# A two-block transformer kernel: the first weight unit behind fresh features is multiplied tile by tile for both of its outputs, and four waits are moved

### Which function is being tuned?

```python
def reference(x, mem, ...):
    x = first_block(x, mem, ...)      # gated mLSTM + pooling mixer, norm, cross attention, norm, grouped top-2 experts, norm
    return second_block(x, c_2, ...)

def second_block(x, c, ...):
    x = x + _grid_pos_embed(rows, D_MODEL)
    m_l = split(silu(c) @ mod_w + mod_b, 6)
    hl = _modulate(x, m_l[0], m_l[1])                 # layer norm, times (1 + scale), plus shift
    yl = _hyena(hl, ...)
    x = _ln_affine(DEEPNORM_ALPHA_2 * x + (1.0 + m_l[2]) * yl, ln_g[0], ln_b[0])
    hl = _modulate(x, m_l[3], m_l[4])
    return _ln_affine(DEEPNORM_ALPHA_2 * x + (1.0 + m_l[5]) * _expert_choice_moe(hl, ...), ln_g[1], ln_b[1])

def _hyena(h, ...):
    u = _centred_conv3(h @ w_in + b_in, conv_w, conv_b)     # 1024 -> 3072
    v, x1, x2 = split(u, 3)
    z = x1 * long_conv(v, 0)                                # rfft, times a filter's spectrum, irfft
    z = x2 * long_conv(z, 1)
    return z @ w_out + b_out                                # 1024 -> 1024
```

### What does the change do?

It does five things. (1) The first loads of x and of the first weight unit are cut into halves and smaller and interleaved, and each half of the unit is split by itself; ScalarE's first table is loaded ahead of the first arrival. (2) In `project` the first unit behind fresh features runs over the tiles k outside and the two outputs inside, in two banks. (3) VectorE's norm can make the low part of tile k-2 behind its product for tile k (used for x1 and h2). (4) In the third norm ScalarE normalises the rows of tile t+1 before it empties those of t, VectorE empties three of the eight half tiles, and TensorE takes the means of the first three tiles ahead of the last. (5) At the convolutions' end the output projection no longer waits for the last update before its first unit, but behind it, and one weight split moves into the loop's second-last chunk.

```diff
-            for half in range(2):
-                sp.dma_start(x[:, 4 * half:4 * half + 4, :], ins["x"][:, 4 * half:4 * half + 4, :]).then_inc(s_x[half], 16)
-            load(ins["stream"][BASE["in"]])
+            half = UNIT // 2
+            sp.dma_start(x[:, 0:2, :], ins["x"][:, 0:2, :]).then_inc(s_x[0], 16)
+            sp.dma_start(ring[:, 0, 0:half], ins["stream"][BASE["in"]][:, 0:half]).then_inc(s_first, 16)
+            sp.dma_start(x[:, 2:4, :], ins["x"][:, 2:4, :]).then_inc(s_x[1], 16)
+            sp.dma_start(ring[:, 0, half:UNIT], ins["stream"][BASE["in"]][:, half:UNIT]).then_inc(arrived[0], 16)
...
+            sp.dma_start(x[:, 4:8, :], ins["x"][:, 4:8, :]).then_inc(s_x[2], 16)
@@ TensorE: project
+            def project(units, high, low, b, n=S, fresh=0, halves=False, then=lambda u: None):
                 for u in range(units):
+                    if u == 0 and fresh:
+                        w = split_unit(not halves)
+                        o = [begin(b), begin_next(b)]
+                        for k in range(KD):
+                            if halves and k == 0:
+                                pe.wait_ge(s_fwlo, 1)
+                            if halves and k == KD // 2:
+                                pe.wait_ge(s_wlo, low_parts.n)
+                            if k < fresh:
+                                tiles_split[0] += 1
+                                pe.wait_ge(s_flo, tiles_split[0])
+                            for j in range(2):
+                                at = slice(COLS * k + P * j, COLS * k + P * j + P)
+                                product(o[j][:, 0:n], [w_[:, at] for w_ in w], [high[:, k, :], low[:, k, :]],
+                                        k == 0, k == KD - 1, b)
+                        used()
+                        then(u)
+                        continue
@@ TensorE: third norm
+            for t in range(ST - 1):
+                rows_turned(t)
+            means_o = begin(bk_d)
+            tile_means(0)
+            rows_turned(ST - 1)
+            for t in range(1, ST):
+                tile_means(t)
@@ TensorE: behind the convolutions
-            pe.wait_ge(s_ie, 2 * CHUNKS)
...
+            def inverse_emptied(u):
+
+                if u == 0:
+                    pe.wait_ge(s_ie, 2 * CHUNKS)
+
+            project(4, f_high, z_low, bk_a, fresh=KD, then=inverse_emptied)
@@ ScalarE: third norm
+            normal_rows(0)
+            for t in range(2):
+                normal_rows(t + 1)
                 for half in range(2):
+                    bk.emptied.inc(rows_out(t, half))
+            normal_rows(ST - 1)
+            bk.filled.n += 2
+            step.inc(rows_out(ST - 1, 0))
...
+            act.wait_ge(s_rowe, 3)
+            bk.emptied.inc(act.activation(tiny[0:1, 0, 7:8], zero[0:1, :], ACT.Copy), 4)
             split()
@@ ScalarE: convolutions
+                    if i == CHUNKS - 2:
+                        split()
+                    if i == CHUNKS:
+                        act.wait_ge(s_tf, 2 * CHUNKS)
+                        split()
                     if order:
...
-                if i == CHUNKS - 1:
-                    split()
-                    act.wait_ge(s_tf, 2 * CHUNKS)
-                    split()
@@ VectorE: layer_norm
-                for k in range(KD):
-                    tt(cen[:, k, :], cen[:, k, :], o, ALU.mult).then_inc(s_lnm, 1)
-                let_go(o)
+                for k in range(KD + 2):
+                    if k < KD:
+                        tt(cen[:, k, :], cen[:, k, :], o, ALU.mult).then_inc(s_lnm, 1)
+                    if k == KD - 1:
+                        let_go(o)
+                    if k >= 2 and low_out is not None:
+                        low_out(k - 2)
@@ VectorE: third norm
+            def rows_out(t, half):
+
+                dve.wait_ge(s_ma, ROWS_BACK + 2 * t + half + 1)
+                o = psum[:, (2 * t + half) % 4, :]
+                for n in range(4):
+                    k = 4 * half + n
+                    ins_ = ts(x[:, k, P * t:P * t + P], o[:, P * n:P * n + P], vcol("ln_moe_g", k), ALU.mult,
+                              vcol("ln_moe_b", k), ALU.add)
+                ins_.then_inc(s_rowe, 1)
...
+            rows_out(2, 0)
+            rows_out(2, 1)
+            rows_out(ST - 1, 1)
@@ VectorE: convolutions
                 if i - 2 >= QUARTERS:
                     low_of_z(i - 2)
-            split(2)
+                if i == CHUNKS - 2:
+                    split()
+            low_of_z(CHUNKS - 2)
             update(CHUNKS - 1)
-            low_of_z(CHUNKS - 2)
             low_of_z(CHUNKS - 1)
+            split()
```

More of the change, by code:

```diff
@@ L462, in build @@
         s_csil = sem("c_silu")
-        s_x = [sem(f"x_in{half}") for half in range(2)]
+        s_x = [sem(f"x_in{n}") for n in range(3)]
+        s_first = sem("first_half_arrived")
+        s_fwhi, s_fwlo = sem("first_half_high"), sem("first_half_low")
         s_gb = sem("gate_rows")
@@ L512, in build @@
         s_plast = sem("last_pos_added")
+        s_rowe = sem("rows_emptied_by_dve")
         s_pos = sem("pos_in")
@@ L565, in modulation_in @@
                     .then_inc(s_min[b], 16)
-            for half in range(2):
-                sp.dma_start(x[:, 4 * half:4 * half + 4, :], ins["x"][:, 4 * half:4 * half + 4, :]).then_inc(s_x[half], 16)
-            load(ins["stream"][BASE["in"]])
+            half = UNIT // 2
[3 more added lines that the diff above has]
+            sp.dma_start(ring[:, 0, half:UNIT], ins["stream"][BASE["in"]][:, half:UNIT]).then_inc(arrived[0], 16)
+            used.n += 1
+            turn[0] += 1
+            sp.dma_start(x[:, 4:8, :], ins["x"][:, 4:8, :]).then_inc(s_x[2], 16)
             small = [(wgate[:, :, 0:4], ins["wgate"][:, :, 0:4]), (wgate[:, :, 32:36], ins["wgate"][:, :, 4:8]),
@@ L796, in _ @@
                 at = slice(P * t, P * t + P)
-                pool.wait_ge(s_ea, ROWS_BACK + 2 * t + 2)
+                if t < 2:
+                    pool.wait_ge(s_ea, ROWS_BACK + 2 * t + 2)
+                else:
+                    pool.wait_ge(s_rowe, 2)
                 pool.tensor_tensor(x[:, :, at], x[:, :, at], pos[:, :, at], ALU.add).then_inc(s_px, 1)
@@ L834, in mm, with begin_next @@
                 return ins_
+            def begin_next(b):
+                if b.filled.n + 1 >= len(b.banks):
+                    pe.wait_ge(b.emptied.sem, b.filled.at(2 - len(b.banks)))
+                return b.bank(1)
             def read(b, ago=0):
@@ L867, in _, with split_unit @@
             tiles_split = [0]
-            def split_unit():
+            def split_unit(wait=True):
                 n, slot_ = low_parts.n, split_slot(low_parts.n)
-                pe.wait_ge(s_wlo, low_parts.at(1))
+                if wait:
+                    pe.wait_ge(s_wlo, low_parts.at(1))
                 low_parts.n += 1
@@ L882, in product @@
                 mm(o, lhs[1], rhs[0], False, stop, ends if stop else None)
-            def project(units, high, low, b, n=S, fresh=0, then=lambda u: None):
+            def project(units, high, low, b, n=S, fresh=0, halves=False, then=lambda u: None):
                 for u in range(units):
+                    if u == 0 and fresh:
[16 more added lines that the diff above has]
+                        continue
                     w = split_unit()
@@ L891, in project @@
                         for k in range(KD):
-                            if k < fresh and u == 0 and j == 0:
-                                tiles_split[0] += 1
-                                pe.wait_ge(s_flo, tiles_split[0])
                             at = slice(COLS * k + P * j, COLS * k + P * j + P)
@@ L927, in summed @@
                 pe.wait_ge(s_ed, bk_d.filled.n - KD + k + 1)
[L929 to L933, removed]
-                    for k in range(KD):
-                        mm(o[32 * t:32 * t + 32, 0:P], mean_w[:, 0:32], src[:, k, P * t:P * t + P], k == 0,
-                           k == KD - 1, bk_d if k == KD - 1 and t == ST - 1 else None)
             def token_means(src, ready):
@@ L1009, in after_o @@
                     network(2)
-            project(4, f_high, x_low, bk_d, fresh=KD, then=after_qk)
+            project(4, f_high, x_low, bk_d, fresh=KD, halves=True, then=after_qk)
             project_tok(2, f_high, x_low, ST, bk_a, then=after_v)
@@ L1329, in _, with rows_turned @@
             assert bk_a.filled.n == ROWS_BACK, bk_a.filled.n
-            for t in range(ST):
+            def rows_turned(t):
                 pe.wait_ge(s_rown, t + 1)
@@ L1337, in _, with tile_means @@
                            bk_a if j == 3 else None, tr=True)
-            def pos_added(t):
+            def tile_means(t):
                 if t < ST - 1:
@@ L1344, in pos_added @@
                     pe.wait_ge(s_plast, 1)
-            layer_norm(x, region(2), pos_added, token_means_by_tile)
+                for k in range(KD):
```

(98 more changed lines are left out.)

### What did one profiled run look like?

How to read it: one execution, slowest core, us unless ns; L and a number is a source line. 1 busy time by engine, 2 the same in 40 slices (tenths; PEclk the granted TensorE clock), 3 DMA queues, 4 the chain that set the end, 5 groups by cost and what they waited for, 6 DMA issues and landing times.

```text
span 2212.7 us, 24979 instructions
## 1 busy us (share of the span) xinstructions
PE 1913.4 (86%) x9708; PEld 1119.5 (51%) x9708; DVE 776.6 (35%) x1309; ACT 540.1 (24%) x929; POOL 233.8 (11%) x173
## 2 busy tenths in 40 slices
PE   7898999978998857999987699897979798888877
PEld 5775797654444435888973243333324232333333
DVE  5436463445444445558844311011111011010103
ACT  4765573331221236221125000000000000000002
POOL 0760520001111120003400000000000000000000
PEclk9897999988999977999997899999999999999998
DMA  5650532076999972313117399999999999999994
GB/s 204 228 193 37 228 134 77 1 271 242 422 422 421 416 269 115 133 58 107 49 55 304 157 413 421 416 419 418 417 420 415 422 413 422 413 422 414 420 416 177
DMA packets 125320, 630.63 MB, mean 285 GB/s; under 512 B 13595, under 2 KB 30363, under 8 KB 70332
## 3 DMA queue, kind: packets, MB, share of 16 engines
q1 hardware_dynamic: 110716, 598.65, 67.1%
q10 hardware_dynamic: 11136, 18.61, 2.2%
q0 software_dynamic: 3392, 12.32, 1.5%
HBM read 608.83 MB, written 20.71 MB: 285 GB/s over the span
## 4 chain that ended last, share of the span: by engine, by line
PE 52%; DMA 30%; DVE 6%; ACT 6%; POOL 2%; issue 2%; SPq 2%; ACTq 0%; DVEq 0%; POOLq 0%
PE psum L829 50%; DMA arena<-in_w 14%; DMA ring<-in_w 9%; DMA ring<-in_moe 5%; PE psum L827 2%; ACT arena L1517 1%; DMA ring<-in_stream 1%; POOL arena L732 1%; DVE arena L1925 1%; DVE weights_low L1925 1%; SPq L552 1%; ACT arena L1552 1%; ACT weights_high L1535 1%; DVE arena L1933 1%; ACT arena L1576 1%
## 5 line engine op out<-in xcount | busy, mean ns | idle before, releaser
L829 PE MATMUL psum<-ring,arena 128*64 128x512 f32 x3048 | 683.2, 596 | 90.8 <-DMA ring<-in_w 58.4
L829 PEld LDWEIGHTS psum<-ring,arena 128*64 128x64 f32 x3048 | 238.8, 137 | 508.1 <-issue 502.9
L1517 ACT ACTIVATE arena<-psum 128x512 f32<-128x512 f32 (+3 forms) x207 | 110.6, 554 | 1015.7 <-PE psum L829 984.2
L829 PE MATMUL psum<-arena 128*64 128x512 f32 (+5 forms) x1138 | 300.3, 564 | 57.7 <-DMA arena<-in_w 43.8
L829 PE MATMUL psum<-features_high_part,weights_high 128*128 128x512 f32 x576 | 231.2, 401 | 28.1 <-DVE weights_low L1925 15.4
L829 PE MATMUL psum<-arena_low,weights_high 128*128 128x512 f32 (+1 forms) x704 | 251.8, 376 | 0.0
L829 PEld LDWEIGHTS psum<-arena 128*64 128x64 f32 (+2 forms) x1138 | 129.9, 161 | 227.1 <-issue 215.3
L829 PE MATMUL psum<-features_high_part,weights_low 128*128 128x512 f32 x576 | 228.4, 397 | 0.0
L1925 DVE TENSOR_TENSOR arena<-psum,arena 128x512 f32<-128x512 f32 (+2 forms) x48 | 28.9, 602 | 376.1 <-PE psum L829 284.0
L1925 DVE TENSOR_TENSOR weights_low<-ring,weights_high 128x2048 fp32r<-128x2048 f32 x46 | 110.2, 2400 | 120.4 <-ACT weights_high L1535 113.2
L829 PEld LDWEIGHTS psum<-arena_low,weights_high 128*128 128x128 f32 x704 | 131.1, 193 | 23.2 <-issue 0.2
(11 more groups left out here) (255 smaller groups left out, 1764.4 us busy)
## 6 DMA issues: line engine op xcount, KB each, us to landing
ring<-in_w SPq DMA_DIRECT2D x288, 1024.0 KB, 24.3
arena<-in_w SPq DMA_DIRECT2D x96, 1024.0 KB, 26.0
ring<-in_moe SPq DMA_DIRECT2D x93, 1024.0 KB, 19.5
ring<-in_stream SPq DMA_DIRECT2D x54, 1024.0 KB, 6.7
arena<-in_stream SPq DMA_DIRECT2D x16, 1024.0 KB, 4.9
in_spectra<-ring ACTq DMA_DIRECT2D x8, 1024.0 KB, 27.3
ring<-in_spectra SPq DMA_DIRECT2D x8, 1024.0 KB, 5.9
y_places<-arena ACTq DMA_DIRECT2D x15, 512.0 KB, 8.3
```

Of the source, the lines that this page charges most:

```text
L829: ins_ = pe.matmul(o, lhs, rhs, start=start, stop=stop)
L1517: bk.emptied.inc(act.activation(dst, o, func, **more))
```

### How fast was the old version?

| | |
|---|---|
| median of 3 runs | 2214.96 us |
| the profiled execution's own time | 2214.4 us |
| its span | 2212.7 us |
| TensorE busy | 1913.4 us (86%) |
| VectorE busy | 776.6 us (35%) |
| ScalarE busy | 540.1 us (24%) |
| GpSimd busy | 233.8 us (11%) |
| moved by DMA | 630.63 MB, mean 285 GB/s |
| chain that ended last | PE 52%, DMA 30%, DVE 6%, ACT 6%, POOL 2% |

### What happened to the run time?

New time over old: 0.9964, so close to no change.

The changed kernel took 2206.6 us (median of 20 runs, 2199.81 to 2212.62) against 2214.64 us for the kernel before (20 runs, 2208.14 to 2221.22): a ratio of 0.9964, with a 95% interval of 0.9953 to 0.9974. So 8.0 us were won, and the interval holds 5.8 to 10.4 us. Timed a second time, beside another kernel, the changed kernel came out at 0.9963 (0.9950 to 0.9976).

What follows compares the result with a forecast made beforehand. A chain of stages, TensorE pacing the dense ones, then 900 us of expert weights streamed, so earlier gains carry through: 5.5 + 2.9 + 4.7 - 0.5 = 12.6 us won, giving 2202 us, range 2194 to 2209.

Steps and rivals of the forecast that it cites:

- Start: First loads: TensorE begins some 5 us earlier, but two transfers precede the third weight unit's load; 0 to 1 us lost.
- Third norm: TensorE's matmuls of the means, ending at 844.66 us before, were put to end near 839; 5.5 us won.
- First unit behind the norm: Unit ends near 871.3 us instead of 876.3, but the next unit's low part is ready at 873.4; 2.9 us won.
- Convolutions' end: Output projection starts right behind the inverse, 7 us won, less a split of about 2.25 us; net 4.7 us.
- starting right behind the inverse: Convolutions' end: removes TensorE's 5.39 us idle until 1119.62 and the low-clock start, worth 1.6 us more; 7 us won.
- The price of the split inside the loop: Convolutions' end: about 2.25 us ahead of VectorE's products starting at 1096.27 us, which feed the last inverse.

### Why the forecast had the direction and most of the mechanism right, and 4.6 us too much gain

The forecast was 2202 us from a sum of 12.6 us; measured were 2206.6 us and 8.0 us (interval 5.8 to 10.4). That is inside its range of 2194 to 2209, but the chance of 0.58 went to a gain of more than half a per cent, and it was 0.36%. Of the 4.6 us too much, 1.7 lie in the third norm, 1.4 at the convolutions' end, 1.0 at the start and 0.1 in the first unit behind the norm; the other 0.4 is the distance between the traces' sum, 8.4 us, and the timing.

**The main cause of the gain** is three waits shortened on one serial path ahead of the last 1045 us, which stayed as they were: the third norm, the first unit of the Hyena input projection, and the start of the output projection. With each of these alone put back as before, traces give about 3.8, 2.8 and 3.1 us for them. The tile-by-tile order wins 0.85 us more at the output projection; that and the 3.1 overlap in the 3.3 us by which the stretch from the convolutions' fourth chunk to the output projection's end shrank. 3.8 + 2.8 + 3.3, less about 1.5 us at the start, is 8.4 us, beside the 8.0 timed. The low parts made inside the norm were never undone alone: with them and the old order the input projection took 151.77 us, as in the kernel before (151.75), so alone they win nothing there.

**Start: counted 0 to 1 us lost, 0.5 in the sum. Right mechanism, a little worse.** The forecast said that TensorE would begin earlier but then wait for the chain behind the third weight unit, whose load is issued later. The first matmul moved from 15.38 to 9.22 us, but TensorE then waited 4.20 us for small vectors that landed later too, and GpSimd's sums behind the third weight unit set its release. That release is 1.5 us later in the mean of seven traces against three. With the old first loads alone put back it was at 64.73 us, against 65.92, and the time was 0.9962 of the kernel before, against 0.9964. So the loss is seen at the release and not in the time. How much of it reaches the third norm is open: in the trace with the old loads the norm began no earlier, as the stage of the first block's experts took 2.3 us more.

**Third norm: 5.5 us forecast, 3.8 measured.** This step was mis-sized: the forecast put nothing for a wait of TensorE ahead of the last transposes. ScalarE's chain did get shorter, from 17.38 to 13.55 us between its first and last rows, 3.8 us. The forecast took the means of the first tiles, done early, as a further saving, and it is there: from the last transposes to VectorE's centring it is 8.21 us (835.69 to 843.90) in place of 10.33, 2.1 us less. But TensorE works in order, and the first tile's means stand ahead of the last transposes: they wait for GpSimd's addition at 829.67 us, which waited for the position table (issued at 821.70), and then take 3.59 us for 16 matmuls. The last rows were ready at 833.44 us and their transposes started at 835.69, 2.25 us later, where it had been 0.05. The forecast read neither the table's landing nor that order. Delivering the table by token tile removed that wait (again 0.05 us) and still gained nothing beyond the spread (24.96 us for the stretch, against 25.25): GpSimd's addition then met VectorE's two-input pair, which took 4.56 us in place of 2.59. The Trainium skill (SBUF — State Buffer, section "Who interferes with whom") says that a VectorE instruction with two SBUF inputs contends with a GpSimd instruction that reads SBUF, one being held until the other is done. The trace agrees: the addition began while the pair's first instruction ran and took 3.14 us in place of 2.35, and the pair's second instruction took 3.26 us in place of 1.28 and ended 1.08 us behind the addition.

**First unit behind the norm: 2.9 us forecast, 2.8 measured.** The forecast said that the unit would end near its last tile, and that the next unit's low part would then be the bound. So it came out: TensorE's next wait is for that low part, until 871.04 us. With the old order put back the stretch from the norm's centring to the projection's end was 151.77 and 151.76 us in two traces, against 149.01. Timed beside each other the two kernels were at 0.9981 and 0.9963 of the kernel before, while a first timing of five runs had given 0.9952, so the size of this step rests on the traces.

**Convolutions' end: 4.7 us forecast, 3.3 measured.** The forecast's 7 us for starting right behind the inverse were right: idle time and projection together went from 52.80 (5.39 + 47.41) to 45.98 us (1115.31 to 1161.29). The price of the split inside the loop was put at its own duration, about 2.25 us. Counted from the first row of 80 matmuls of the convolutions, the last inverse started 91.87 us later in place of 89.68, so 2.2 us, as forecast. The step that failed is what this does to the clock, which the forecast put at nothing. TensorE's wait ahead of the inverse grew from 2.48 to 4.67 us, and the granted clock fell: 0.59 over 1107 to 1111 us, where it had been 1.00. From the inverse's start to the projection's it was then 8.51 us (1106.80 to 1115.31), where the inverse alone had taken 7.17, 1.3 us more. In all three traces with the short wait (2.47 or 2.48 us) the inverse takes 7.17 us, in all seven with the long one (4.67 or 4.68) 8.81 to 8.86. With the old end put back the kernel took 0.9980 of the time before, against 0.9964, and the stretch that ends with the output projection 149.49 us, against 146.36.

**What made the comparison harder.** Two stretches that the change doesn't touch take one of several lengths by chance: 110 matmuls near 180 us took 22.2 to 22.5 or 25.9 to 26.2 us, and the convolutions' first chunks 19.3, 21 or 22 us, both lengths in traces of the kernel before and of changed ones. From the two first traces alone one would have charged the change with a loss of 2.7 us that isn't there. The lengths go with the granted clock: over the 110 matmuls its mean was 0.72 in all five traces where they took the longer time and 0.84 or 0.85 in the five others, and in the kernel before it stood at 0.50 until about 194 us in the first trace and until about 187 in the second. Over the first chunk's forward transform it was 0.80 in the first trace and 0.65 in the second. The Trainium skill (TensorE: Matmul & The Clock Gate, section "What's actually happening") says that the activity window of the clock gate runs freely and is not reset by the kernel's start. By that rule the same code would meet it differently in each execution, and the two traces of the same kernel agree. That this is why the clock rises at different times was not shown by itself.

### What carries over to other kernels?

An engine works in order: when a piece of work is moved ahead of another, look up what the moved piece waits for, since the one behind now waits for it too. Work put into the gap-free part of a loop can cost more than its own duration: here the split delayed the last inverse by 2.2 us, and the longer wait of TensorE cost 1.3 us more through its clock. For changes of a few microseconds compare stages between common marks in several traces, the kernel before among them; one pair of spans can differ from the timed gain by more than a part of the change is worth.

### What did the runs show of the hardware that was not expected?

- Two idle times of TensorE ahead of the same 32 matmuls gave two clocks: after 2.48 us the granted clock stayed at 1.00 and they took 7.17 us; after 4.67 us it was 0.59 in the next microseconds and they took 8.86 us. Three and seven traces agree within 0.05 us.
- A VectorE pair with two inputs in SBUF took 4.56 us beside a GpSimd addition and 2.59 us without one. All of the loss is in its second instruction, 3.26 us in place of 1.28; the addition took 3.14 and 2.35 us.
- A load of 2 MB cut into four by token tile let its first reader start 5.50 us after the issue in place of 7.97 us, while issuing it took the queue 4.37 us in place of 0.34.
- Runs of the changed kernel differ by up to 13 us (2199.8 to 2212.6). The two stretches named above differ by 6.3 us in sum between the two traces of the kernel with the old order of the first units (48.14 and 41.86 us).
